# Modulation weights by input channel, column groups of the array, and the first key job in halves

### What is the reference?

```python
silu_c = jax.nn.silu(c)
silu_cc = jax.nn.silu(c_ctx)
mod_x = (silu_c @ w_mod[layer] + b_mod[layer])[:, None, :]
mod_c = silu_cc @ w_mod[layer] + b_mod[layer]
sh1, sc1, g1, sh2, sc2, g2 = jnp.split(mod_x, 6, axis=-1)
csh1, csc1, cg1, csh2, csc2, cg2 = jnp.split(mod_c, 6, axis=-1)
h_x = modulate(rmsnorm(x, attn_norm[layer]), sh1, sc1)      # h * (1 + scale) + shift
h_c = modulate(rmsnorm(ctx, attn_norm[layer]), csh1, csc1)
...
p = (h @ w_in).astype(jnp.float32)      # keys, values, queries, gates of two head groups
```

### What does the change do?

`w_mod` is laid out and loaded as eight pieces of 128 input channels by all 2048 output columns (1 MB each), with the context behind the fourth. With each piece TensorE makes four products, one for each quarter of the columns, and quarter g is written to rows 32g and 32g+1 of bank g. ScalarE copies out quarters 1 and 3, VectorE 0 and 2. The first weight piece is split in halves, later in both engines' order, and the first 24 products of K0 wait by halves of the channels. Cut to its core:

```diff
...
         h_hi = own.h_hi[1]
         recb = sb("recb", [P, TB, REC])
+        flat_kn = lambda x: x[:, :, :].rearrange("p k n -> p (k n)")
         wst = [hi_space[1], hi_space[3], recb[:, :, :].rearrange("p t n -> p (t n)")[:, 0:KD * 512].rearrange("p (k n) -> p k n", k=KD), w_raw[3]]
         ytmp = sb("ytmp", [P, 8, BT])
-        mod_rows = ytmp[0:2, :, :].rearrange("p a n -> p (a n)")
+        wst_at = lambda k: flat_kn(wst[k // 2])[:, 2048 * (k % 2):2048 * (k % 2) + 2048]
+        ROW0 = [0, 32, 64, 96]
+        mod_rows = lambda g: ytmp[0:2, 2 * g:2 * g + 2, :].rearrange("p a n -> p (a n)")
         sq, sq_lo = pair("sq", [P, 2, 512])
         sq_hi, ones_r = sb("sq_hi", [P, 2, 512], F32R), sb("ones_r", [P, P], F32R)
...
         tab_in, col_in, conv_in, heads_in, small_in, sel_in = (
             sem("tab_in"), sem("col_in"), sem("conv_in"), sem("heads_in"), sem("small_in"), sem("sel_in"))
-        wmod_in = [sem(f"wmod_in{g}") for g in range(4)]
+        wmod_in = [sem(f"wmod_in{k}") for k in range(KD)]
         w_in = [sem(f"w_in{p}") for p in range(len(W_PIECES))]
         w_split, w_done = sem("w_split"), sem("w_done")
         w_first, w_first_split = [sem(f"w_first{i}") for i in range(2)], sem("w_first_split")
+        w_first_done = sem("w_first_done")
         h_first = sem("h_first")
         x_in, rec_out = sem("x_in"), sem("rec_out")
         zeroed, sel_done, w2_done = sem("zeroed"), sem("sel_done"), sem("w2_done")
         silu_a, silu_v, mod_full, mod_done, nega_a, nega_done = (
             sem("silu_a"), sem("silu_v"), sem("mod_full"), sem("mod_done"), sem("nega_a"), sem("nega_done"))
-        row_full, row_out = sem("row_full"), sem("row_out")
+        row_full, row_act, row_dve = sem("row_full"), sem("row_by_act"), sem("row_by_dve")
         job_full, conv_step, conv_done, silu_done = sem("job_full"), sem("conv_step"), sem("conv_done"), sem("silu_done")
         act_evac, bk_evac, narrow_done = sem("act_evac"), sem("bk_evac"), sem("narrow_done")
         ones_done, sq_raw, sq_split = sem("ones_done"), sem("sq_raw"), sem("sq_split")
...
                 sp.dma_start(w_raw[W_GROUP[p]][:, :, 0:c1 - c0], t[f"w_piece{p}"]).then_inc(w_in[p], 16)
             sp.dma_start(col[:, :], t["cols"]).then_inc(col_in, 16)
-            for g in range(4):
-                sp.dma_start(wst[g][:, :, :], t["w_mod"][g]).then_inc(wmod_in[g], 16)
-                if g == 2:
+            for k in range(KD):
+                sp.dma_start(wst_at(k), t["w_mod"][k]).then_inc(wmod_in[k], 16)
+                if k == 3:
                     sp.dma_start(xt[:, :, :], x_at[0]).then_inc(x_in, 16)
                     sp.dma_start(tab[:, :, :], t["table"][:, 0:2 * P].rearrange("p (a b) -> p a b", a=2)).then_inc(tab_in, 16)
             for half in range(2):
...
                 if i >= 4:
                     job_gone(pe, *JOB_SEQ[i - 4])
-                pe.wait_ge(w_done, JOB_PIECE[kind(j)] + 1)
+                if (b, j) != (0, "K0"):
+                    pe.wait_ge(w_done, JOB_PIECE[kind(j)] + 1)
                 hi, lo = h_hi[:, b % 2, :, :], h_lo[:, b % 2, :, :]
                 a, g = acc(b, j), W_GROUP[JOB_PIECE[kind(j)]]
                 if kind(j) in ("K", "V", "Q", "BKT", "BQT"):
...
                     for c in range(2):
                         at = slice(col0 + c * P, col0 + (c + 1) * P)
                         for k in range(KD):
+                            if (b, j, c) == (0, "K0", 0) and k % (KD // 2) == 0:
+                                half = k // (KD // 2)
+                                pe.wait_ge(h_done, half + 1)
+                                pe.wait_ge(w_first_done if half == 0 else w_done, 1)
                             terms = (w_hi[g], hi), (w_hi[g], lo), (w_lo[g], hi)
                             for n, (w, h) in enumerate(terms):
                                 mm = pe.matmul(a[:, c * BT:(c + 1) * BT], w[:, k, at], h[:, k, :],
...
                 pe.matmul(PL[i % 2][:, :], ones_r[:, :], sq_hi[:, i % 2, :], start=True, stop=False)
                 pe.matmul(PL[i % 2][:, :], ones_r[:, :], sq_lo[:, i % 2, :], start=False, stop=True).then_inc(l2_full, 1)
-            def mod_rows_of(g):
-                pe.wait_ge(wmod_in[g], 16)
-                for k in range(KD):
-                    mm = pe.matmul(PA[g][0:2, :], silu_c[:, :, k], wst[g][:, k, :], start=k == 0, stop=k == KD - 1)
-                mm.then_inc(row_full, 1)
+            def mod_rows_of(k):
+                pe.wait_ge(wmod_in[k], 16)
+                for g in range(4):
+                    mm = pe.matmul(PA[g][ROW0[g]:ROW0[g] + 2, :], silu_c[:, :, k], wst_at(k)[:, 512 * g:512 * g + 512], start=k == 0, stop=k == KD - 1)
+                    if k == KD - 1:
+                        mm.then_inc(row_full, 1)
             pe.wait_ge(silu_v, 3)
-            for g in range(3):
-                mod_rows_of(g)
+            for k in range(KD - 1):
+                mod_rows_of(k)
             sum_squares(0)
-            mod_rows_of(3)
+            mod_rows_of(KD - 1)
             pe.wait_ge(tab_in, 16)
-            pe.wait_ge(row_out, 4)
-            for c in range(2 * KD):
-                mm = pe.transpose(PL[0][:, 2 * c:2 * c + 2], mod_rows[:, c * P:(c + 1) * P], ident[0:2, 0:2])
+            for g in range(4):
+                pe.wait_ge(row_act if g % 2 else row_dve, g // 2 + 1)
+                for c in range(4 * g, 4 * g + 4):
+                    mm = pe.transpose(PL[0][:, 2 * c:2 * c + 2], mod_rows(g)[:, (c % 4) * P:(c % 4 + 1) * P], ident[0:2, 0:2])
             mm.then_inc(mod_full, 1)
             for b in range(NBLK):
-                pe.wait_ge(h_done, 2 * (b + 1))
+                if b:
+                    pe.wait_ge(h_done, 2 * (b + 1))
                 job(b, "K0")
                 job(b, "K1")
                 job(b, "V0")
...
                 act.activation(w_hi[0][:, ks, :], w_raw[0][:, ks, :], ACT.Copy).then_inc(w_first_split, 1)
             act.wait_ge(zeroed, 1)
-            for g in range(4):
-                if g == 2:
-                    square(0)
-                if g == 3:
-                    root(0)
-                    split_first(0)
-                    split_first(1)
-                act.wait_ge(row_full, g + 1)
-                act.activation(mod_rows[:, 512 * g:512 * g + 512], PA[g][0:2, :], ACT.Copy).then_inc(row_out, 1)
+            square(0)
+            root(0)
+            for g in (1, 3):
+                act.wait_ge(row_full, 4)
+                act.activation(mod_rows(g), PA[g][ROW0[g]:ROW0[g] + 2, :], ACT.Copy).then_inc(row_act, 1)
+            split_first(0)
             act.wait_ge(mod_done, 3)
             form_h(0, 2)
             form_h(0, 3)
             split_h(0)
+            split_first(1)
             act.wait_ge(heads_in, 32)
             act.activation(nega[:, :], nega[:, :], ACT.Exp).then_inc(nega_a, 1)
             split_w(1)
...
             sum_channels(dve, 0)
             scale_x(0)
-            rest_first(0)
-            rest_first(1).then_inc(w_done, 1)
+            for g in (0, 2):
+                dve.wait_ge(row_full, 4)
+                dve.tensor_copy(mod_rows(g), PA[g][ROW0[g]:ROW0[g] + 2, :]).then_inc(row_dve, 1)
             dve.wait_ge(mod_full, 1)
             dve.tensor_tensor(mod[:, :, :], PL[0][:, 0:4 * KD].rearrange("p (c s) -> p c s", s=2), lanes(col[:, 0:2 * KD], 2), ALU.add).then_inc(mod_done, 1)
             dve.wait_ge(mod_done, 1)
...
             form_h(0, 1)
             dve.wait_ge(h_dve, 2)
             dve.tensor_copy(h_hi[:, 0, 0:4, :], h_raw[:, 0, 0:4, :]).then_inc(h_first, 1)
+            rest_first(0).then_inc(w_first_done, 1)
             rest_h(0)
+            rest_first(1).then_inc(w_done, 1)
             dve.wait_ge(nega_a, 1)
             dve.tensor_scalar(nega[:, :], nega[:, :], -1.0, None, ALU.mult).then_inc(nega_done, 1)
             dve.wait_ge(sel_in, 16)
...
     cols = [i[n] for n in ("b_mod", "attn_norm", "ffn_norm", "c", "c_ctx")]
     made = {
         **{f"w_piece{p}": by_partition(np.concatenate(w_state if p < STATE_PIECES else w_own, 1)[:, c0:c1]) for p, (c0, c1) in enumerate(W_PIECES)},
-        "w_mod": np.stack([by_partition(i["w_mod"][0][:, 512 * g:512 * g + 512]) for g in range(4)]), "w_gate_up": gate_up, "cols": np.concatenate([column(a) for a in cols], 1),
+        "w_mod": np.ascontiguousarray(i["w_mod"][0][:, :2 * D].reshape(KD, P, 2 * D)), "w_gate_up": gate_up, "cols": np.concatenate([column(a) for a in cols], 1),
         "w_mod_rest": i["w_mod"][0][:, 2 * D:].reshape(KD, P, MOD_PIECES, MODC).transpose(2, 0, 1, 3).reshape(MOD_PARTS, P, MODC),
         "ctx_t": by_channel(i["ctx"][0]), "table": table, "masks": masks,
     }
```

### Where does the old version spend its time?

The page is one execution under the profiler, slowest core; times in us unless marked ns, Lnnn a source line. Parts: engine busy times, 40 slices in busy tenths (PEclk is TensorE's granted clock), DMA queues, the critical chain, the costliest instruction groups (busy, mean ns, idle before and its releaser), DMA issues. The chain is left out here.

```text
span 1083.2 us, 18796 instructions; the slowest of 8 cores (1070.3 to 1083.2 us)
## 1 busy us (share of the span) xinstructions
PE 984.8 (91%) x7140; PEld 859.6 (79%) x7140; DVE 656.1 (61%) x1354; ACT 505.8 (47%) x1096; POOL 297.5 (27%) x385
## 2 busy tenths in 40 slices
PE   5797999999999999988888989887898979999996
PEld 0295989889898998978777988766777459999995
DVE  0586566675757757436489677766476445554554
ACT  0535253442524525155535888675722344444442
POOL 0161415043140522203114844876520000000000
PEclk9898999999999999998999999989898989999998
DMA  8932525435254362647645444212162804544531
GB/s 272 313 115 64 171 59 186 150 110 191 65 190 116 129 205 62 202 137 249 169 129 167 147 130 119 60 40 59 40 214 65 285 15 182 193 175 175 179 133 40
DMA packets 55531, 154.38 MB, mean 143 GB/s; under 512 B 6641, under 2 KB 34065, under 8 KB 47634
## 3 DMA queue, kind: packets, MB, share of 16 engines
q1 hardware_dynamic: 55442, 153.18, 44.8%
HBM read 123.92 MB, written 29.25 MB: 141 GB/s over the span
## 5 line engine op out<-in xcount | busy, mean ns | idle before, releaser
L511 PE MATMUL acc<-h_hi_r,first_r 128*128 128x256 f32 x640 | 121.0, 289 | 5.6 <-DVE h_lo_r L798 5.6
L673 ACT ACTIVATE ytmp<-ytmp 128x512 f32<-128x512 f32 x38 | 24.0, 632 | 188.5 <-DVE ytmp L876 188.5
L511 PEld LDWEIGHTS acc<-h_hi_r,first_r 128*128 128x128 f32 x640 | 103.3, 197 | 5.6 <-DVE h_lo_r L798 5.6
L520 PE MATMUL acc<-w_hi_r,h_hi_r 128*128 128x512 f32 (+1 forms) x296 | 105.6, 357 | 0.0
L2750 PE MATMUL ga<-h_hi,gu_hi 128*128 128x256 f32 x352 | 100.9, 287 | 4.0 <-DVE h_lo_r L2908 4.0
L520 PE MATMUL acc<-w_hi_r,h_lo_r 128*128 128x512 f32 (+1 forms) x296 | 103.5, 350 | 0.0
L520 PE MATMUL acc<-w_lo_r,h_hi_r 128*128 128x512 f32 (+1 forms) x296 | 103.2, 349 | 0.0
L1025 POOL TENSOR_TENSOR sq<-ytmp 128x512 f32<-128x512 f32 x20 | 24.4, 1218 | 283.4 <-ACT ytmp L673 283.4
L2750 PE MATMUL ga<-h_lo_r,gu_hi 128*128 128x256 f32 x352 | 100.8, 286 | 0.0
L2750 PE MATMUL ga<-h_hi,first_r 128*128 128x256 f32 x352 | 100.7, 286 | 0.0
L511 PE MATMUL acc<-h_lo_r,first_r 128*128 128x256 f32 x320 | 92.1, 288 | 0.0
(11 more groups left out here) (378 smaller groups left out, 2543.9 us busy)
## 6 DMA issues: line engine op xcount, KB each, us to landing
records<-recb SPq DMA_DIRECT2D x9, 2832.0 KB, 15.9
first<-w_gate_up SPq DMA_DIRECT2D x22, 1024.0 KB, 5.7
mod_w<-w_mod_rest SPq DMA_DIRECT2D x128, 128.0 KB, 2.3
wd<-w_down SPq DMA_DIRECT2D x22, 512.0 KB, 3.5
w_lo<-w_piece SPq DMA_DIRECT2D x4, 2048.0 KB, 14.5
xt<-x_chain_t SPq DMA_DIRECT2D x7, 1024.0 KB, 8.1
rin_even<-records SPq DMA_DIRECT2D x12, 512.0 KB, 3.6
first<-records SPq DMA_DIRECT2D x22, 256.0 KB, 4.7
```

The lines of the kernel that those rows point to most:

```text
L511: mm = pe.matmul(a[:, c * BT:(c + 1) * BT], w[:, k, at], h[:, k, :], start=k == 0 and n == 0, stop=k == KD - 1 and n == 2)
L520: mm = pe.matmul(a[:, 0:GROUP_COLS[g]], h[:, k, tok], w[:, k, :], start=k == 0 and n == 0, stop=k == KD - 1 and n == 2)
L673: act.activation(y, y, ACT.Silu).then_inc(silu_done, 1)
```

### How long did it take before?

| what | value |
|---|---|
| time, median of 3 (lowest to highest) | 1082.13 us (1081.71 to 1083.15) |
| span of the profiled execution, slowest core (core 4) | 1083.2 us |
| spans of the eight cores | 1070.3 to 1083.2 us |
| TensorE matmul busy | 984.8 us (91%) |
| VectorE busy, ScalarE busy | 656.1 us (61%), 505.8 us (47%) |
| DMA share of its engines from 12 to 36 us | 0.95 to 1.02 |
| TensorE idle before K0 of block 0, by the waits | 5.6 us |
| VectorE busy from 65 to 76 us | 10.68 of 11.00 us |
| granted clock 44 to 51.1 us, 51.1 to 55.3 us, 55.3 to 65 us | 0.82, 0.50, 1.00 |

### Faster or slower?

The edit hardly moved the run time (-0.24%).

The changed kernel takes 1079.07 us, median of 22 runs (lowest 1075.90), beside 1082.31 us for the kernel before in 22 runs interleaved with them. The ratio is 0.9976, 95% interval 0.9966 to 0.9987, which is 2.6 us less (1.4 to 3.7). The medians are taken over all runs; the ratio leaves out disturbed ones.

A forecast was written before the change was run, and what follows sets the result against it. The prediction took VectorE's nearly idle-free chain in block 0, fed by the next weight piece, to limit the gain: TensorE resumes about 2.4 us earlier, so 1082.1 - 2.4 = 1079.7 us, range 1077.0 to 1082.3.

The forecast's parts named there:

- Modulation ready 4 to 7 us earlier, by fewer products behind the last landing: Opening, TensorE: four products left behind the last modulation piece (0.86 us overlapped, 3.4 us not) instead of eight (7.03 us).
- Whether column groups overlap hardly matters: Opening, TensorE: overlapped or one by one (0.86 or 3.4 us), the 2.4 us gain stays about the same.
- K0 effectively 2.5 to 5 us earlier: First key job, TensorE: first half begins near 45 to 48 us, second half waits for the second weight rest.
- ScalarE's split of piece 1 can move only from 49.75 to about 49.3 us: Opening, ScalarE: splitting the second weight piece is limited by its landing at 49.3 us, so it hardly moves.
- about 35.6 us either way: Opening, loads: the last modulation piece lands at the same time before and after, having the same bytes ahead.
- The convolution of K0 from 59.0 to 57.5 us: Block 0, VectorE: second weight piece's rest starts near 53.0 us, ends near 57.4 us; two convolutions of 2.7 us follow.
- The rest of the third piece (piece 2) 2.5 us earlier, and from there no loss: Block 0, VectorE: rest starts near 64.9 instead of 67.39 us, then almost no idle until TensorE's awaited narrow copy.
- The way to be slower, with TensorE at its low pace and groups that do not overlap, near 1102 us: Opening, TensorE: 64 passes of 0.86 us take 55 instead of 30 us, ending some 20 us late; slower 0.12.

### Why was the prediction right, and where its steps were off?

The prediction was 1079.7 us, 2.4 us less; measured were 1079.07 us and 2.6 us less (1.4 to 3.7). Its frame held: much of the opening's gain is lost on the way, since VectorE in block 0 waits for the next weight piece as well as for K0, the first key job. That the number came so close is partly luck. The 2.4 us were 1.5 us for the convolution of K0 and about 1 us more from an earlier rest of the third weight piece. Measured were 3.5 us for the convolution, nothing more from that rest, and 0.3 us less at the last block.

**The main cause.** The change makes the modulation gains ready 6.8 us earlier (46.3 to 39.5 us, means of eight cores). By K0's end 5.4 us are left. VectorE can begin K0's convolution only when K0 is done and when it has made the rest of weight piece 1, the second one. That rest needs the piece landed (47.5 us), 3.6 us of ScalarE's split and 4.4 us of its own. This path ends at 55.6 us, K0 at 53.6 us. Before, K0 ended last, at 59.0 us. So the convolution starts 3.5 us earlier instead of 5.4 us. Core 4 before and after:

```profile
59.02 0.88 DVE L871 TENSOR_SCALAR ytmp<-acc,convc 128x256 f32<-128x256 f32 x2 [1.15 <-PE acc L511]
...
55.01 0.87 DVE L884 TENSOR_SCALAR ytmp<-acc,convc 128x256 f32<-128x256 f32 x2
```

From there to the end of block 0 nothing is gained or lost. This holds in all six kernels (means of eight cores, us):

| kernel | convolution of K0 starts | of K1 | rest of piece 2 starts | ends | second narrow copy of block 0 |
|---|---|---|---|---|---|
| before | 59.08 | 64.84 | 67.45 | 70.52 | 86.55 |
| changed | 55.61 | 59.44 | 62.93 | 67.06 | 83.07 |
| changed, K0 waits for both halves | 56.27 | 61.92 | 64.53 | 67.72 | 83.74 |
| changed, all quarters in rows 0 and 1 | 56.50 | 62.26 | 64.87 | 67.95 | 83.97 |
| changed, piece 1 loaded behind piece 2 | 59.05 | 61.65 | 66.36 | 70.49 | 86.46 |
| changed, K0 waits and rows 0 and 1 | 59.38 | 65.14 | 67.75 | 70.83 | 86.85 |

The narrow copy comes 27.4 to 27.5 us behind the start of K0's convolution each time, whatever K1 does. The changed kernel's 3.5 us become 3.2 us at the last block and 2.7 us in the mean span. With piece 1 loaded behind piece 2, K0 started as early as in the changed kernel, but the whole gain was gone (ratio to before 0.9998, narrow copy 3.4 us later). With all quarters in rows 0 and 1 and K0 waiting for both halves, K0's end came back to 59.3 us and the gain was gone as well (1.0002, 3.8 us later). Both paths have to be early.

**Modulation ready 4 to 7 us earlier, by fewer products behind the last landing: right, with its terms a little off.** Measured were 6.8 us. From the last landing to the end of the products it took 7.4 us before and 1.9 us now, 5.5 us less, where 7.03 less 0.86 us had been set. The piece itself landed 0.9 us earlier, which had been put at nothing, and the copies and transposes behind the products gave 0.4 us. The four column groups do overlap: the 8 passes of a piece take 1.89 us, against 3.60 us with all four quarters in rows 0 and 1 and the passes at full pace. Against 6.9 us at the same slow pace (8 times 0.86 us) that is 3.6 times. The Trainium skill, page "TensorEngine Tiling (Array Packing)", section "Theoretical Speedup", gives up to 4 times for a small dimension of at most 32; the trace agrees.

**"Whether column groups overlap hardly matters": right only while K0 starts by halves.** With all quarters in rows 0 and 1 the products ended 3.3 us later and block 0 ended 0.9 us later. With K0 waiting for both halves besides, the groups decide over 3.1 us (3.78 less 0.67).

**K0 effectively 2.5 to 5 us earlier: slightly short.** K0's end moved by 5.4 us.

**The failed step: ScalarE's split of piece 1 can move only from 49.75 to about 49.3 us.** It moved by 2.3 us on average, not 0.45 us. Of this, 1.1 us is idle room: over eight cores the piece had landed at 48.7 us, and core 4, from which 0.45 us had been read, was one of the late ones with 49.3 us. The other 1.2 us is the landing itself, now 47.5 us, which had been taken as fixed. The last modulation piece had been forecast for about 35.6 us either way, "since the bytes ahead of it are the same"; that was true of the bytes and false of the moment, as it landed at 34.7 us. In the four kernels whose eight smaller pieces came first and piece 1 before piece 2, piece 1 landed at 47.1 to 47.5 us, also where K0 started as late as before (51.3 us), so the earlier landing goes with the loads and not with the engines. Whether it is the size of the pieces, their order or the rows' length was not tried.

**The convolution of K0 from 59.0 to 57.5 us: off with it.** It moved by 3.5 us: 2.3 us by piece 1 and 1.2 us that it had waited for K0 behind the rest.

**The rest of the third piece (piece 2) 2.5 us earlier, and from there no loss: both halves of this step failed.** It started 4.5 us earlier, but took 4.13 us instead of 3.07 us on all eight cores, which gave 1 us back. The reason is a GpSimd addition (h_lo, 128x1024, 2.4 us). It starts 6.5 us behind the start of K0's convolution, with ScalarE's silu and three GpSimd instructions between them, on every core of all six kernels. The rest of piece 2 starts behind it, 1.9 us before the change and 0.8 us after, and ends 2.55 or 2.56 us behind the addition's end, again on every core of all six kernels. GpSimd before the change, core 4, whose rest ended at 70.46 us, and its first row after:

```profile
65.51 6.95 POOL L362 TENSOR_TENSOR h_lo<-h_lo 128x1024 f32<-128x1024 f32 x3
...
61.50 6.94 POOL L366 TENSOR_TENSOR h_lo<-h_lo 128x1024 f32<-128x1024 f32 x3
```

At the pace of piece 1's rest (4096 elements a row in 4.4 us) the 2432 elements need 2.6 us, an estimate, so none of this work seems to be done while the addition runs. The Trainium skill, page "SBUF — State Buffer", section "Who interferes with whom", has it that a VectorE instruction with two inputs in SBUF contends with a GpSimd instruction that reads SBUF, and that the port pair they share is an exclusive lock. Both instructions are of these kinds, and the trace agrees with its 2.55 us wherever the rest started. This is why an earlier K1 or an earlier split of piece 2 brought nothing here, and why only K0's convolution counted. No kernel was run with the addition in another place.

**The way to be slower, with TensorE at its low pace and groups that do not overlap, near 1102 us: half true, and harmless.** Short bursts did keep TensorE at its low pace up to the last piece: 1.89 us for two passes of four overlapped products, near twice 0.86 us, though the granted clock read 1.00. As the groups overlapped, that cost about 1 us and not 20 us. With all quarters in rows 0 and 1 the passes followed each other almost without gaps and came to 0.43 us each after the first few, so the two halves of that rival exclude each other here.

What stays open: the 0.8 us between block 0's end (-3.5 us) and the mean span (-2.7 us). A mean span is itself uncertain by more: with K0 waiting for both halves it was 1070.6 us, 2.6 us under the changed kernel, though block 0 ended 0.67 us later. The time alone does not tell apart the changed kernel and those with one part undone; the marks of block 0 do.

### What carries over to other kernels?

When an opening is shortened, follow the next load and its preparation to the engine where they meet the shortened path. The gain is the shift of whichever path ends last: here K0 at 59.0 us before, and the rest of piece 1 at 55.6 us after. Read the slack of such a load on all cores: one core's landing misjudged it here by 0.6 us. Behind that point, check that an instruction's end follows its start: the rest of piece 2 started 4.5 us earlier and ended 3.5 us earlier, since its end followed a GpSimd addition. Two measures that shorten the same path behind a second limit are worth little singly and much together, so undo them both before calling either one useless: here 0.7 and 0.9 us singly, 3.8 us together.

### What did the runs show of the hardware?

Four products with 2 stationary columns each, to rows 0, 32, 64 and 96 of four banks, run side by side in plain float32: 8 passes of 128x512 in 1.89 us.

A VectorE subtraction of 128x2432 with both inputs in SBUF, started while a GpSimd addition of 128x1024 ran, ended 2.55 or 2.56 us behind the addition's end in all 48 core traces of the six kernels. Its shown duration, 3.07 to 4.14 us for the same work, includes the time in which it was held up.

The granted clock in the profile does not always tell TensorE's pace. Busy times by window of the changed kernel, core 4 (window, us, then the engines, granted clock, DMA share, GB/s):

```profile
8.00:36.00 28.00, 15.57 (x66) 1.26 (x58) 4.58 (x7) 3.15 (x4) 1.76 (x2) 1.00 1.00 332
```

The kernel before, core 4:

```profile
12.00:18.00 6.00, 5.59 (x7) 0.89 (x8) 0.00 (x0) 0.00 (x0) 0.00 (x0) 1.00 1.00 330
18.00:29.00 11.00, 11.00 (x27) 2.21 (x26) 0.00 (x0) 0.59 (x1) 0.00 (x0) 1.00 1.02 329
```

The granted clock reads 1.00 (2.4 GHz) in all three. Yet in the changed kernel every group of 8 passes takes 1.89 us, which is two passes in a row at 0.86 us and a little more. That is the pace of the first passes of the kernel before, of which 7 stand in its first window; behind them, without gaps, a pass takes 0.43 us, and the 11 us of the second window hold 27. Here the duration of an instruction of known shape is the better clock.
